# Zero matmuls on TensorE ahead of the waits of the attention stages

**Profiler page.** The page is one execution under the profiler, slowest core; times in us unless marked ns, Lnnn a source line. Parts: engine busy times, 40 slices in busy tenths (PEclk is TensorE's granted clock), DMA queues, the critical chain, the costliest instruction groups (busy, mean ns, idle before and its releaser), DMA issues. The chain is left out here.

```text
span 3259.7 us, 48084 instructions
## 1 busy us (share of the span) xinstructions
PE 2983.5 (92%) x19655; PEld 2763.9 (85%) x19671; DVE 1337.8 (41%) x2287; ACT 942.8 (29%) x1828; POOL 97.3 (3%) x81
## 2 busy tenths in 40 slices
PE   5998878889799999999979988788998999999997
PEld 4998657759699999999959976676787999999996
DVE  4024647711733333333361247576126333333334
ACT  4122436622411212111231235365133111112121
POOL 0000011100000000000000000111000000000000
PEclk8999779969899999999989988799798999999999
DMA  7111220022111111111131113101211111111121
GB/s 261 50 55 55 89 93 2 16 91 71 62 65 51 62 54 41 62 52 64 60 105 53 43 54 130 53 2 42 92 49 57 52 42 48 50 40 44 46 78 55
DMA packets 135332, 203.15 MB, mean 62 GB/s; under 512 B 8352, under 2 KB 90320, under 8 KB 134672
## 3 DMA queue, kind: packets, MB, share of 16 engines
q1 hardware_dynamic: 135200, 201.27, 18.2%
HBM read 170.45 MB, written 31.00 MB: 62 GB/s over the span
## 5 line engine op out<-in xcount | busy, mean ns | idle before, releaser
L1446 PE MATMUL ps<-hh,wh 128*128 128x352 f32 x2304 | 758.2, 329 | 51.4 <-DVE hl L1030 50.0
L1448 PE MATMUL ps<-hh,wl 128*128 128x352 f32 x2304 | 748.0, 325 | 0.0
L1447 PE MATMUL ps<-hl,wh 128*128 128x352 f32 x2304 | 746.6, 324 | 0.0
L1446 PE MATMUL ps<-uh,wh 128*128 128x352 f32 x1536 | 499.7, 325 | 4.3 <-DVE modn L1414 2.8
L1447 PE MATMUL ps<-ul,wh 128*128 128x352 f32 x1536 | 493.0, 321 | 0.0
L1448 PE MATMUL ps<-uh,wl 128*128 128x352 f32 x1536 | 492.8, 321 | 0.0
L1446 PEld LDWEIGHTS ps<-hh,wh 128*128 128x128 f32 x2304 | 439.1, 191 | 57.5 <-issue 39.6
L1447 PEld LDWEIGHTS ps<-hl,wh 128*128 128x128 f32 x2304 | 440.5, 191 | 0.4
L1448 PEld LDWEIGHTS ps<-hh,wl 128*128 128x128 f32 x2304 | 438.6, 190 | 0.0
L1424 DVE TENSOR_TENSOR y<-ps,y 128x352 f32<-128x352 f32 x384 | 199.1, 524 | 439.0 <-PE ps L1448 438.8
L1004 DVE TENSOR_TENSOR wl<-raw,wh 128x2048 fp32r<-128x2048 f32 (+1 forms) x90 | 206.2, 2291 | 379.8 <-ACT wh L560 379.8
(11 more groups left out here) (247 smaller groups left out, 4004.2 us busy)
## 6 DMA issues: line engine op xcount, KB each, us to landing
ada_v<-w_ada SPq DMA_DIRECT2D x32, 1024.0 KB, 7.1
raw<-w_up SPq DMA_DIRECT2D x32, 1024.0 KB, 5.4
raw<-w_down SPq DMA_DIRECT2D x32, 1024.0 KB, 4.9
x_kept<-xr SPq DMA_DIRECT2D x12, 1408.0 KB, 5.7
raw<-w_in SPq DMA_DIRECT2D x16, 1024.0 KB, 5.0
xf<-x_kept SPq DMA_DIRECT2D x2, 4224.0 KB, 12.6
xr<-x_kept SPq DMA_DIRECT2D x2, 4224.0 KB, 13.1
ada_w<-w_ada SPq DMA_DIRECT2D x8, 1024.0 KB, 14.0
```

Source lines behind the costliest of these rows:

```text
L1446: pe.matmul(out, w_hi, m_hi, start=start and k == 0, stop=False)
L1447: pe.matmul(out, w_hi, m_lo, start=False, stop=False)
L1448: return pe.matmul(out, w_lo, m_hi, start=False, stop=stop and k == nk - 1)
```

**Timings so far.**

- Median of 3 runs: 3256.94 us (3252.76 to 3267.4)
- Profiled execution, its own time: 3261.51 us
- Span of the profile: 3259.7 us
- Mean granted TensorE clock: 0.932 of full speed
- TensorE matmul busy: 2983.5 us, 92%
- VectorE busy: 1337.8 us, 41%
- ScalarE busy: 942.8 us, 29%

**Task.**

```python
qs, kswa, vswa, qf, kf, vf, lf = project(h, w_in[l], b_forget[l], pos_p)
o = jnp.concatenate([swa_prompt(qs, kswa, vswa, sinks[l]), fox_prompt(qf, kf, vf, lf)], axis=-1)
xp = xp + gt1 * rms_norm(jnp.dot(o, w_out[l]), g_post_mix[l])
xp = mlp_sublayer(xp, sh2, sc2, gt2, g_pre_mlp[l], g_post_mlp[l], w_up[l], w_down[l])
...
# swa_prompt, per chunk of 64 frames, with the two chunks before it
p = sink_softmax(s, sink)
# fox_prompt, per block of 128 frames, causal
s = s + Fi[..., None] - Fk[:, :, None, :]
p = jax.nn.softmax(s, axis=-1)
```

**Change tried.** A helper multiplies a block of zeros by constants and adds the product into a PSUM bank, so that the bank's content stays as it is. It is called in the three attention stages, ahead of waits, and once ahead of the output projection. No other instruction changes, except one more wait for a window that left its bank ahead of one of the calls.

```diff
+            def keep_busy(out, times):
+
+                for _ in range(times):
+                    pe.matmul(out, zerob[:, :], cb[:, 0:out.shape[-1]], start=False, stop=False, skip_group_check=True)
...
                 def p_transposes(w):
                     W = P if w % 8 == 0 else 256
+                    if w >= 1:
+                        pe.wait_ge(sm("so_lo"), l * 16 + max(0, w - 2))
+                        keep_busy(ps[:, 6, 256:512] if w % 2 else ps[:, 7, 384:512], 6)
                     pe.wait_ge(sm("s_norm"), l * 16 + w + 1)
...
                         modulate(ps[:, 7, 256:256 + P], ada_v)
+                    else:
+                        keep_busy(ps[:, 6, 256:512], 6)
                     pe.wait_ge(sm("st_lo"), l * 16 + w + 1)
...
                 pe.wait_ge(sm("rtr_ev"), (l + 1) * NR)
+                keep_busy(ps[:, 2, 0:256], 40)
                 for w in range(-2, 17):
                     if 0 <= w + 2 < 16:
                         scores(w + 2)
+                    if w < 0:
+                        keep_busy(ps[:, 6, 256:512], 30)
...
                 def p_transposes(t, e, first):
                     pr = l * 4 + t
                     i = FOX_ORDER[e % 8]
+                    if 3 <= e <= 13:
+                        keep_busy(ps[:, 6, :], 2)
+                    elif e != 2 and not (first and e < 2):
+                        keep_busy(ps[:, 7, :], 2)
                     pe.wait_ge(sm("fs_exp"), pr * 16 + e + 1)
...
                     if part == 0:
+                        keep_busy(ps[:, bank, :], 2)
                         pe.wait_ge(sm("ft_lo"), pr * NFT + BT[2 * jj + 1] + NBT[2 * jj + 1])
...
                     if w == 0:
+                        keep_busy(ps[:, 7, 256:512], 30)
                         pe.wait_ge(sm("zero_ok"), 1)
...
                 for w in range(4):
+                    keep_busy(ps[:, 7, 256:512], 10)
                     pe.wait_ge(sm("a_norm"), l * 4 + w + 1)
...
                     ins.then_inc(sm("at_mm"), 1)
+                    keep_busy(ps[:, 7, 256:512], 6)
                     pe.wait_ge(sm("at_ev"), l * 4 + w + 1)
...
+                keep_busy(ps[:, 5, :], 15)
                 pe.wait_ge(sm("ao_lo"), 2 * (l + 1))
```

**Predicted.** TensorE bounds the whole kernel, but not the attention stages alone. Per layer, 10 us won in the sliding window, 10 in the sample attention, 7 lost in FoX: 13 us, 26 in two layers, giving 3232 us, range 3192 to 3270.

**Effect.** Change in run time: +0.89%.

The kernel takes 3286.94 us, median of five runs (3284.97 to 3290.87), against 3256.94 us before (five runs, 3252.08 to 3267.4): ratio 1.0089, 95% interval 1.0067 to 1.0111. It is slower by 30 us, although the mean granted clock rose from 0.932 to 0.959. The profiled execution took 3284.97 us, with a span of 3283.2 us. The trace of the kernel before is of an execution of 3261.51 us, above its median, so the two traces differ by less than the medians.

The account below looks back on a forecast made before the run.

Parts of the forecast that it names:

- FoX: the step that failed: FoX stage: 41 us of zeros a layer fit into 15 us of transpose waits and behind matmul tails; 7 us lost.
- The clock in FoX: FoX stage: clock already at 0.96, so FoX can gain at most 4% from the clock.
- The sliding window: Sliding-window stage: most zeros fit in 20.8 us of waits, clock near 1.0 instead of about 0.8; 10 us won a layer.
- The sample attention: Sample attention: score matmuls, some 20 us at 0.50, partly at full clock, output projection starts warm; 10 us won a layer.
- The way to the other side: FoX loses 20 us a layer, zeros not in waits; clock still falls among narrow matmuls; 3285 us; slower by over 0.5%: 0.17.

**Why the prediction was wrong.**

The prediction was 3232 us, faster by 25; the kernel became slower by 30. Point by point:

**FoX: the step that failed.** The prediction let 15 us of a layer's 41 us of zeros go into waits and put 7 us down as lost, so some 19 us had to fit behind the ends of other matmuls. FoX lost 26.1 us in layer 0 and 25.5 in layer 1. This is the main cause of the measured outcome: with the zeros of FoX alone taken out, FoX went back from 209.7 to 183.5 us and the kernel to 3251.26 us, below the 3262.48 of the kernel before, measured beside it on one chip. With the zeros there cut from 512 to 64 columns, FoX took 188.7 us: the loss is mostly the time of their columns in TensorE's in-order stream. With only the zeros ahead of the transposes left, FoX took 14.2 us more in layer 0 than without zeros, and with only those ahead of the products 7.9 us more.

In the trace two zero matmuls take 0.43 us between the last matmul of the scores and the transposes. The Trainium skill, in "TensorE: Matmul & The Clock Gate", section "Wait — 56ns, not 53.3ns?", gives 215.7 ns from start to start at 512 columns and full clock; the trace agrees, 0.43 us for a pair. An estimate from this pair for all 90 of a layer is 39 us. The waits in layer 0 shrank by 8.7 us and the stage grew by 26, so only some 4 us are left for overlap of any other kind, where the prediction needed 19. The price of a zero matmul was about right; the overlap behind matmul ends was mostly not there.

**What the sum of waits hid.** The prediction read the waits as a total (15.2 us of this wait, in a window that begins 21 us into the stage; over the whole stage it is 18.3). Where they lie can be seen in the timeline of the kernel before, at the head of the transposes (in brackets the idle time before them); the two longest waits of one head pair:

```profile
539.75 0.98 PE L1681 MATMUL ps<-ident,pbuf 128*128 128x128 f32 x5 [3.20 <-DVE ptl L1283]
...
561.24 0.93 PE L1681 MATMUL ps<-ident,pbuf 128*128 128x128 f32 x5 [1.42 <-DVE ptl L1283]
```

and of the kernel after:

```profile
533.42 1.07 PE L1698 MATMUL ps<-ident,pbuf 128*128 128x128 f32 x5 [2.90 <-DVE ptl L1283]
...
558.15 0.92 PE L1698 MATMUL ps<-ident,pbuf 128*128 128x128 f32 x5 [0.53 <-DVE ptl L1283]
```

The long wait, 3.2 us, comes once in each of the four head pairs, together 12.8 of the layer's 18.3 us of this wait. It lies at the first block with five transposes, the third of the pair, and that is just where the change leaves its transposes' zeros out (`e != 2`). It is still there after, at 2.90 us. The second wait, 1.42 us, lies at a block that has its zeros, and there it fell to 0.53. The zeros went to the other blocks, where most transposes began without waiting, and about 12 us of other waits a layer were left to fill with 39 us of zeros. Moving zeros into the long wait was not tried.

**The clock in FoX.** Said to have at most 4% to give. That held past the start of the stage: the clock was 0.96 before and after over 40 us. In the first 40 us, which hold the wait of 12.0 us, it was 0.82 before and 0.79 after, so the zeros did not lift it there either.

**The sliding window.** Said: 10 us won a layer. Won: 13.0 in layer 0 and 1.6 in layer 1. The mechanism was right: the zeros took up waiting, and the clock rose. Windows of the kernel before, two of layer 0 and two of layer 1:

```profile
362.00:377.00 15.00, 14.96 (x126) 11.59 (x127) 9.95 (x17) 6.36 (x21) 0.00 (x0) 0.77 0.35 122
377.00:392.00 15.00, 13.53 (x118) 10.69 (x117) 8.89 (x18) 6.88 (x27) 0.00 (x0) 0.77 0.29 99
...
1977.00:1992.00 15.00, 13.53 (x137) 10.56 (x135) 12.11 (x21) 9.27 (x34) 0.00 (x0) 1.00 0.42 141
1992.00:2007.00 15.00, 13.53 (x135) 10.54 (x134) 11.31 (x23) 7.91 (x29) 0.00 (x0) 1.00 0.41 141
```

and of the kernel after, layer 0:

```profile
362.00:377.00 15.00, 14.04 (x146) 11.21 (x146) 11.25 (x21) 8.35 (x29) 0.00 (x0) 1.00 0.41 141
377.00:392.00 15.00, 14.77 (x145) 12.29 (x146) 9.10 (x19) 6.93 (x26) 0.00 (x0) 0.89 0.41 141
```

In these windows the zeros lift layer 0 from 0.77 to between 0.89 and 1.00; over the first 30 us of the stage the clock went from 0.50 to 0.77 and 0.66. In layer 1 the clock had come up by itself for a part of the stage, and less was left to win there. The prediction took one mean clock of about 0.8 for both layers. With these zeros the stage took 147.5 to 151.7 us in all ten traced cases (two layers of this kernel and of four variants that differ from it in FoX alone). Without zeros only two cases are traced, 161.5 and 150.2 us, so the 13 us rest on one of them.

**The sample attention.** Said: the scores run part of the time at full clock, the output projection starts warm, 10 us won a layer. Won: 6.2. The first and the last matmuls of the scores, layer 0 before:

```profile
672.44 1.29 PE L1779 MATMUL ps<-kst,aqs 64*32 64x160 f32 x16 [3.79 <-ACT aqs L560]
L1785 PE MATMUL ps<-cb x8: 229/229/229, 676.5 to 698.7; 32*32 32x32 bf16 x8
```

and after:

```profile
685.10 0.75 PE L1798 MATMUL ps<-kst,aqs 64*32 64x160 f32 x16 [0.41 <-ACT aqs L560]
L1804 PE MATMUL ps<-cb x8: 173/229/229, 687.2 to 706.3; 32*32 32x32 bf16 x8
```

From the first score matmul to the last it is 26.3 us before and 21.2 after: behind the 30 zeros the scores began at 1.00, kept it for about 5 us and then fell to 0.50; no zeros stand between them. That is 5 of the 6.2 us. In the second half the clock came back to 0.93 and 1.00, but from the last score matmul to the end of the stage it took 19.4 us before and 19.0 after: the higher clock did little more than pay for the zeros that stand there. The output projection did start warm (granted clock 1.00 from 725.6 us on, against 0.50 up to 722 us before), but from the end of this stage to the next layer's first score matmul the kernel after took only 0.5 us less (1213.5 against 1214.0).

**The way to the other side.** The prediction named it: zeros where TensorE is not waiting, FoX losing 20 us a layer, the clock still falling among the narrow matmuls, 3285 us. The first part happened, and FoX lost more, 26 us. The clock did fall again among the narrow score matmuls, but both other stages still won, 27 us over the two layers. So 3285 us lies near the measured 3286.94 partly by luck. The range of 3192 to 3270 us left this way out.

**What to carry to other kernels.**

A filler matmul is free only in a wait that is there each time it runs, so look up at which iteration the waits lie before filling them: here, of a total of 18 us, 12.8 were four long waits at one block. Where the clock is already near full, as here in FoX at 0.96, a filler has little to win and its columns are paid; where it lay at 0.77, in the sliding window of layer 0, the stage came out 13 us shorter. Judge a change of this sort stage by stage: 27 us won and 52 lost looked like one small difference.

**What was not expected of the hardware.**

- Multiplying zeros raises the clock too: with matmuls of zero weights ahead of its waits, the sliding window of layer 0 was granted 0.89 to 1.00 in place of 0.77.
- A TensorE that is recorded as busy all the time can stay at half clock: the sample's scores, on tiles of 64x32 and 8x32 weights, ran at 0.50 with 5.00 us busy in each 5 us, for some 20 us before and some 15 after. The Trainium skill, in "TensorE: Matmul & The Clock Gate", section "Part 1: The HAM clock gate (the "warmup" mystery)", says that throttled is the default state and that activity releases it. In these windows a record that is busy throughout did not release it, and here the measurement decides.
- The same instructions found the clock at 1.00 or at 0.50: with only the products' zeros left in FoX, the second half of the sample stage ran at full clock in layer 0 and at half in layer 1 of one execution, 51.3 against 62.2 us. What decides it was not settled. In the kernel after, both traced stages took 49.7 us, and its five runs lie within 6 us, less than the 11 us between these two cases. With all of FoX's zeros left out, both took 61.1 us, more than the 55.9 without any zeros: whether zeros in one stage shift the clock of the next was not tested apart.
